# Query and receptance groups of a decoder step: high and low parts of the 64 own tokens side by side in one operand

## The edit

The 64 own tokens' high parts and low parts are copied by GpSimd side by side into one operand of 128 columns (own_pairs). One product with the high weights then gives high times high in partitions 0 to 63 and low times high in 64 to 127; a second, with the 64 high columns, adds high times low weights. So a group block has 8 products instead of 12. The column of the sample token, and for r that of token 447, no longer go through TensorE's groups: VectorE multiplies the raw fp32 weights of each block by one input column and adds them up (edge_products, four per q block and eight per r block, ahead of the block's in_low). When a group is turned, a product with a doubled identity adds its two halves, and small products sum the edge accumulators over the partitions.

```diff
@@ buffers @@
+        edge = early("edge_cols", [128, KT, 2])
+        own2 = [nc.alloc_sbuf_tensor_at(f"own_pairs{n}", [128, KT, 2 * CH], f32r, offset=at)
+                for n, at in enumerate((past_prep + 4 * TOK * 4, rkv_at + 4 * TOK * 4, past_prep))]
...
@@ block.gpsimd @@
+                def pairs_of_own(n, ks):
+                    for y, src in enumerate((ah, al)):
+                        pool.tensor_copy(own2[n][:, ks, y * CH:y * CH + CH], src[:, ks, OWN0:SEQ]).then_inc(own_done, 1)
...
+                for c in range(4):
+                    ks = slice(4 * c, 4 * c + 4)
+                    pool.wait_ge(x_in[c], 16)
+                    for y, n in enumerate((OWN0 - 1, SEQ)):
+                        pool.tensor_tensor(edge[:, ks, y:y + 1], x[:, ks, n:n + 1],
+                                           vt[:, VEC["g_mix"] + 4 * c:VEC["g_mix"] + 4 * c + 4].unsqueeze(2), ALU.mult).then_inc(edge_done, 1)
+                for c in range(4):
+                    pool.wait_ge(xh_done, 4 * c + 4)
+                    pool.wait_ge(xl_done, 4 * c + 4)
+                    pairs_of_own(0, slice(4 * c, 4 * c + 4))
                 add_squares(pool, 1)
+                pool.wait_ge(sq_done, KT)
+                pairs_of_own(1, slice(0, KT))
+                pool.wait_ge(PR.sem, PR.at("yd"))
+                pool.wait_ge(outs, 16)
+                pairs_of_own(2, slice(0, KT))
@@ block.scalar @@
-                        act.activation(ex[0:PAIR, :], ps[0:PAIR, GROUP_BANK[g], :], ACT.Copy).then_inc(GT, 1)
+                        act.activation(ex[:, :], ps[:, GROUP_BANK[g], :], ACT.Copy).then_inc(GT, 1)
@@ block.vector @@
+                def edge_products(i):
...
+                    columns = (1,) if kind == "q" else (0, 1)
+                    dve.wait_ge(W.landed[W.slot[i]], 16 * W.uses[i])
+                    for y, acc in zip(columns, edge_acc[g]):
+                        for e in range(4):
+                            k = 4 * (t % 4) + e
+                            src = W.raw_of(i)[:, 512 * e:512 * e + 512]
+                            if k == 0:
+                                ins = dve.tensor_scalar(acc[:, :], src, edge[:, k, y:y + 1], None, ALU.mult)
+                            else:
+                                dve.wait_ge(edge_sum, edge_steps[0] if e else last_of[g, y])
+                                ins = dve.scalar_tensor_tensor(acc[:, :], src, edge[:, k, y:y + 1], acc[:, :], ALU.mult, ALU.add)
+                            ins.then_inc(edge_sum, 1)
...
+                def prepare_block(i):
+                    if i in group_of:
+                        if i == LAST_GROUP:
+                            dve.wait_ge(outs, 16)
+                        edge_products(i)
+                        dve.wait_ge(edge_sum, edge_steps[0])
+                    W.lo(dve, i)
...
-                W.lo(dve, 1)
-                W.lo(dve, 2)
+                dve.wait_ge(edge_done, 8)
+                prepare_block(1)
+                prepare_block(2)
                 add_squares(dve, 0)
...
-                        W.lo(dve, i + 3)
+                        prepare_block(i + 3)
@@ block.tensor, group_product @@
-                    for e in range(4):
-                        k = 4 * (t % 4) + e
-                        for n, (own, wt) in enumerate(((ah, W.hi_of(i)), (al, W.hi_of(i)), (ah, W.lo_of(i)))):
-                            mm = pe.matmul(ps[0:PAIR, GROUP_BANK[g], :], own[:, k, OWN0 - 2:TOK], wt[:, e * 512:e * 512 + 512],
-                                           start=(k == 0 and n == 0), stop=(k == KT - 1 and n == 2))
+                    own = own2[max(g - 1, 0)]
+                    pe.wait_ge(own_done, 8 if g < 2 else 6 + 2 * g)
+
+                    def high():
+                        for e in range(4):
+                            k = 4 * (t % 4) + e
+                            mm = pe.matmul(ps[:, GROUP_BANK[g], :], own[:, k, :], W.hi_of(i)[:, e * 512:e * 512 + 512],
+                                           start=(k == 0), stop=(k == KT - 1))
+                        return mm
+
+                    def low():
+                        for e in range(4):
+                            k = 4 * (t % 4) + e
+                            mm = pe.matmul(ps[AA, GROUP_BANK[g], :], own[:, k, 0:CH], W.lo_of(i)[:, e * 512:e * 512 + 512],
+                                           start=False, stop=False, skip_group_check=True)
+                        return mm
+                    for part in (low, high) if t % 4 == 3 else (high, low):
+                        mm = part()
@@ block.tensor, turned @@
+                    pe.wait_ge(edge_sum, EDGES[g])
                     for n in range(4):
-                        mm = pe.transpose(ps[:, 5, n * PAIR:n * PAIR + PAIR], ex[0:PAIR, n * 128:n * 128 + 128], C("ident")[0:PAIR, 0:PAIR])
+                        to, cs = ps[:, 5, n * PAIR:n * PAIR + PAIR], slice(n * 128, n * 128 + 128)
+                        pe.matmul(to[:, 2:2 + CH], ex[:, cs], C("ident2"), start=True, stop=True)
+                        if g >= 2:
+                            pe.matmul(to[:, 0:2], edge_acc[g][0][:, cs], C("start")[:, 0:2], start=True, stop=True)
+                        mm = pe.matmul(to[:, 2 + CH:PAIR], edge_acc[g][-1][:, cs], C("start")[:, SEQ - 1:SEQ + 1], start=True, stop=True)
```

More of the change, by code:

```diff
@@ L315, in decoder_kernel @@
         lt = early("lam_tmp", [128, 4])
+        edge = early("edge_cols", [128, KT, 2])
+        edge_done, own_done, edge_sum = sem("edge_cols_done"), sem("own_pairs_done"), sem("edge_sums")
+        own2 = [nc.alloc_sbuf_tensor_at(f"own_pairs{n}", [128, KT, 2 * CH], f32r, offset=at)
+                for n, at in enumerate((past_prep + 4 * TOK * 4, rkv_at + 4 * TOK * 4, past_prep))]
+        own_at = {0: past_prep + 4 * TOK * 4 - 2048, 1: rkv_at, 2: rkv_at + 12 * TOK * 4, 3: past_prep + 4 * TOK * 4}
+        edge_acc = [[nc.alloc_sbuf_tensor_at(f"edge_sum{g}_{y}", [128, 512], f32, offset=own_at[g] + 2048 * y)
+                     for y in range(1 if g < 2 else 2)] for g in range(4)]
         assert early.at <= past_prep
@@ L327, in decoder_kernel @@
         PAIR = OWN + 2
+        LAST_GROUP = kinds.index(("r", RT // 2))
+        EDGES = {g: 4 * sum(1 if kinds[i][0] == "q" else 2 for i in group_of if group_of[i] <= g) for g in range(4)}
         ATT_AT = {17 + h: h for h in range(HEADS - 1)} | {26: HEADS - 1}
@@ L383, in _ @@
             def _(pool):
+                def pairs_of_own(n, ks):
+                    for y, src in enumerate((ah, al)):
+                        pool.tensor_copy(own2[n][:, ks, y * CH:y * CH + CH], src[:, ks, OWN0:SEQ]).then_inc(own_done, 1)
                 pool.dma_start(ids_raw[:, :], pages.to_broadcast([128, PAGES])).then_inc(ids_in, 16)
-                add_squares(pool, 1)
+                pool.wait_ge(vt_in, 16)
+                for c in range(4):
[8 more added lines that the diff above has]
+                    pairs_of_own(0, slice(4 * c, 4 * c + 4))
+                add_squares(pool, 1)
+                pool.wait_ge(sq_done, KT)
[3 more added lines that the diff above has]
+                pairs_of_own(2, slice(0, KT))
             @block.scalar
@@ L494, in attention @@
                     did(dve.tensor_scalar(diag[:, :], C("ident2"), sclc, None, ALU.mult), f"diag{h}")
+                def edge_products(i):
+                    kind, t = kinds[i]
+                    g = group_of[i]
+                    columns = (1,) if kind == "q" else (0, 1)
[10 more added lines that the diff above has]
+                            ins.then_inc(edge_sum, 1)
+                            edge_steps[0] += 1
+                            last_of[g, y] = edge_steps[0]
+                edge_steps, last_of = [0], {}
+                def prepare_block(i):
[5 more added lines that the diff above has]
+                    W.lo(dve, i)
                 def prepared():
```

## The computation

```python
h = _rmsnorm(x, lp['norm_mix_g'])
pin = h @ lp['w_in']                       # x: (tokens, 2048)
pr = pin[..., :RWKV_PROJ]                  # r, k, v and three lora inputs
pq = pin[..., RWKV_PROJ:RWKV_PROJ + DA_DIM]
pk = pin[..., RWKV_PROJ + DA_DIM:RWKV_PROJ + 2 * DA_DIM]
pv = pin[..., RWKV_PROJ + 2 * DA_DIM:]
# _rwkv7_group: every column is mixed with that of the token before
p_prev = jnp.concatenate([prev_row[:, None, :], p[:, :-1]], axis=1)
ps = p + (p_prev - p) * lp['mu']
...
o = attend(q, k, v, lam)
x = x + jnp.concatenate([y_r, y_d], axis=-1) @ lp['w_o']
x = x + _cross_attend(_rmsnorm(x, lp['norm_cross_g']), mem_k, mem_v, lp['w_cq'], lp['w_co'])
hf = _rmsnorm(x, lp['norm_ffn_g'])
x = x + (jax.nn.silu(hf @ lp['w_gate']) * (hf @ lp['w_up'])) @ lp['w_down']
```

## The kernel as it stood

| | |
|---|---|
| median of 3 runs | 1560.51 us (1550.96 to 1575.89) |
| the profiled execution's own time | 1553.28 us |
| its span on the slowest core | 1551.5 us (cores 1539.5 to 1551.5) |
| TensorE busy | 1439.8 us (93%) |
| VectorE busy | 946.5 us (61%) |
| ScalarE busy | 723.4 us (47%) |
| GpSimd busy | 104.6 us (7%) |
| chain that ended last | PE 30%, DMA 15%, DVE 3% |

### Its profile

The page is one execution under the profiler, slowest core; times in us unless marked ns, Lnnn a source line. Parts: engine busy times, 40 slices in busy tenths (PEclk is TensorE's granted clock), DMA queues, the critical chain, the costliest instruction groups (busy, mean ns, idle before and its releaser), DMA issues.

```text
span 1551.5 us, 26880 instructions; the slowest of 8 cores (1539.5 to 1551.5 us)
## 1 busy us (share of the span) xinstructions
PE 1439.8 (93%) x11928; PEld 1113.7 (72%) x11928; DVE 946.5 (61%) x1031; ACT 723.4 (47%) x695; POOL 104.6 (7%) x110
## 2 busy tenths in 40 slices
PE   5899999999999859999899999998989999999997
PEld 4799999999998538888798887764545555555553
DVE  5533332354544556777675555564878878787776
ACT  5432222222211455555454444354667666666665
POOL 0100000000000622334100000000000000000000
PEclk9899999899999769999999999999989999999999
DMA  8144212533331960000178686688999999999994
GB/s 271 61 157 159 71 71 82 122 124 123 113 125 49 285 200 13 3 3 4 59 255 278 243 293 220 215 283 300 323 336 340 339 343 341 343 335 344 334 345 163
DMA packets 52971, 312.97 MB, mean 202 GB/s; under 512 B 7268, under 2 KB 11508, under 8 KB 18678
## 3 DMA queue, kind: packets, MB, share of 16 engines
q1 hardware_dynamic: 48216, 294.47, 55.8%
q0 software_dynamic: 4640, 16.79, 3.4%
HBM read 305.42 MB, written 5.81 MB: 201 GB/s over the span
## 4 chain that ended last, share of the span: by engine, by line
PE 30%; DMA 15%; DVE 3%; ACT 2%; issue 1%; DVEq 0%; ACTq 0%
DMA post_raw<-w 15%; PE ps L1750 9%; PE ps L1940 6%; PE ps L1813 6%; PE ps L1828 6%; DVE post_low L231 2%; ACT post_high L227 1%; PE ps L1881 1%; PE ps L1898 0%; PE ps L1773 0%; DVE q_tokens L1700 0%; DVE x_tokens L1596 0%; PE ps L1849 0%; PE ps L1783 0%; DVE gate_sigmoid L1726 0%
## 5 line engine op out<-in xcount | busy, mean ns | idle before, releaser
L231 DVE TENSOR_TENSOR post_low<-post_raw,post_high 128x2048 fp32r<-128x2048 f32 x212 | 482.2, 2289 | 117.5 <-ACT post_high L227 116.7
L227 ACT ACTIVATE post_high<-post_raw 128x2048 fp32r<-128x2048 f32 x212 | 404.4, 1916 | 262.4 <-DMA post_raw<-w 140.4
L231 DVE TENSOR_TENSOR in_low<-in_raw,in_high 128x2048 fp32r<-128x2048 f32 x50 | 114.5, 2292 | 202.3 <-ACT in_high L227 202.3
L644 PE MATMUL ps<-h_hi,in_high 128*128 128x256 f32 (+2 forms) x1072 | 220.3, 286 | 17.0 <-DVE h_lo L519 15.5
L644 PE MATMUL ps<-h_hi,in_low 128*128 128x256 f32 (+2 forms) x1072 | 220.9, 286 | 0.0
L644 PE MATMUL ps<-h_lo,in_high 128*128 128x256 f32 (+2 forms) x1072 | 219.1, 285 | 0.0
L227 ACT ACTIVATE in_high<-in_raw 128x2048 fp32r<-128x2048 f32 x50 | 95.7, 1915 | 262.9 <-DMA in_raw<-w 262.9
L644 PEld LDWEIGHTS ps<-h_hi,in_high 128*128 128x128 f32 x1072 | 170.7, 193 | 19.6 <-DVE in_low L231 17.4
L644 PEld LDWEIGHTS ps<-h_hi,in_low 128*128 128x128 f32 x1072 | 168.2, 192 | 6.5 <-issue 6.5
L644 PEld LDWEIGHTS ps<-h_lo,in_high 128*128 128x128 f32 x1072 | 168.2, 192 | 0.0
L1940 PE MATMUL ps<-post_high,act_hi 128*65 128x512 f32 x352 | 98.9, 403 | 12.2 <-DVE post_low L231 9.4
(11 more groups left out here) (319 smaller groups left out, 1958.2 us busy)
## 6 DMA issues: line engine op xcount, KB each, us to landing
post_raw<-w SPq DMA_DIRECT2D x212, 1024.0 KB, 24.4
in_raw<-w SPq DMA_DIRECT2D x50, 1024.0 KB, 5.6
k_v_lora<-xt SPq DMA_DIRECT2D x4, 1028.0 KB, 15.2
mem<-memt SPq DMA_DIRECT2D x1, 2048.0 KB, 8.9
mk_o<-mem_keys SPq DMA_DIRECT2D x1, 2048.0 KB
cached_mem_keys<-mkc SPq DMA_DIRECT2D x1, 2048.0 KB, 15.3
cached_mem_values<-mvc SPq DMA_DIRECT2D x1, 2048.0 KB, 21.2
mv_o<-mem_values SPq DMA_DIRECT2D x1, 2048.0 KB
```

What stands on the lines that cost most here:

```text
L227: act.activation(self.hi_of(i), self.raw_of(i), ACT.Copy).then_inc(self.hi_done, 1)
L231: dve.tensor_tensor(self.lo_of(i), self.raw_of(i), self.hi_of(i).bitcast(f32), ALU.subtract).then_inc(self.lo_done, 1)
L644: mm = pe.matmul(ps[:, 2 * (turn[i] % 2) + s, 0:m], wt[:, k * 128:k * 128 + 128], at[:, k, a:a + m], start=(n == 0), stop=(n == len(steps) ...
```

## Expected

TensorE was taken to bound the kernel where the change acts. Gross gain 14.8 us, minus 2.8, 0.9, 1.4 and 5.8 us, net about 4 us: 1555 us predicted, within 1545 and 1570, 94% for within 2%.

## Measured

Run time stayed within half a per cent, up by 0.42%.

Over 20 runs of each kernel the changed one took 1560.37 us (median) and the kernel before 1552.79 us; the ratio is 1.0042, with a 95% interval of 1.0028 to 1.0056, about 6.5 us. Runs in which a whole die was slower, at a lower clock, are left out of every ratio and every mean here. The 1560.51 us that stood in the table of before came from three runs and was too high, so that 1555 us, meant as a gain, would itself have been a small loss.

The account below looks back on a forecast made before the run.

Parts of the forecast that it names:

- TensorE bounds the stage: Input projection, 35 to 500 us: TensorE has only a few waits, and VectorE's edge products mostly fit into its idle time.
- the saving per block: 16 group blocks: 192 products with 512 moving columns become 128, saving 0.93 us per block, 14.8 us gross.
- The wider stationary operand: Group-block products: 128 stationary columns expected at the same pace as 68, 396 ns against 0.39 to 0.40 us.
- the last block of a group: Before the turning: a shorter block only lengthens the wait for exps in three of four groups; minus 2.8 us.
- The price of the turning: At group ends: fp32 products and edge columns add 1.1 us per query group, 1.8 us per receptance group; minus 5.8 us.
- the second query block: Near the start: edge sums go ahead of in_low, TensorE starts 2.2 us later; 0.5 us lost, not 0.9 won; minus 1.4 us.
- The way to the other side: Longer waits near 57 us hold TensorE at the low clock, and VectorE delays in_low; ten late microseconds, 1567 us.
- VectorE's eight sums in a receptance block: Receptance blocks: eight dependent VectorE sums delay in_low; part of the ten late microseconds that would give 1567 us.

## Looking back

### Why the prediction was wrong

The forecast was a gain of about 4 us; the change costs 0.42% (1.0028 to 1.0056), about 6.5 us. The time of 1560.37 us lies inside the stated range, but the direction is the opposite one, and a term was missing from the sum. The main cause is TensorE's clock. At the end of a group of four weight blocks TensorE waits for ScalarE's copy of the group's sums and then turns them with a row of narrow products. The change made this wait longer and the row of narrow products too, so that TensorE dropped from 2.4 to 1.2 GHz at 20 of 24 such places where it had dropped at none. A core spent 17.1 us more at half clock in the input projection, which loses 8.5 us, while the stage grew by 6.1 us. By this difference the change without its clock loss gains 2.4 us in the stage; with ScalarE's copy issued first in both kernels, the changed one ended the stage 2.3 us earlier (495.2 against 497.5 us). Added up from its parts, 14.8 us of products are saved, and 7.7 us of turning, 3.2 us of longer waits for the copy, 2.7 us of a longer wait near the start and the 8.5 us of clock are lost: 7.3 us, where 6.1 were measured.

That the wait is a trigger was shown from both sides. With ScalarE's copy issued ahead of the making of a high part that waits for its DMA, in the changed kernel, no wait was left, and on the six cores of the profiled run that weren't slowed otherwise the clock fell at 2 of 18 such places; there the stage ended 11.7 us earlier. Over all eleven runs the time was that of the kernel before (ratio 1.0004, 0.9971 to 1.0036); in six of them two cores had a lower clock, and in the other five the mean core span was 1539.9 us instead of 1543.8. With only the turning moved earlier in the kernel before, so that its waits were 1.6 us longer in the mean, the clock fell at 21 of 24 and the mean span grew by 7.4 us (ratio 1.0050, 1.0035 to 1.0065). In its profiled run the stage ended 9.3 us later, with 4.8 us more of waiting and 5.5 us lost to half pace per core.

Point by point:

- That TensorE bounds the stage was right, and so was the saving per block: 192 products with 512 columns became 128 at the same pace, and a group block went from 2.78 to 1.86 us, 0.92 us less where 0.93 was forecast. The wider stationary operand cost nothing (395 ns for a product with 128 columns, 394 with 64).
- That the last block of a group gives nothing (2.8 us taken off), because the wait for the copy only gets longer, was right as far as it went: over three waits of a core the sum grew from 2.3 to 5.4 us in the mean. The step that failed is the next: the longer wait was booked as costing just the block's gain, and the clock behind it was put at nothing. It costs more, because the clock falls, by 3.4 or 6.8 us at half pace each time, 14.5 us per core in three turnings or 7.3 us of time.
- The price of the turning was put too low: 5.8 us forecast. Without waits ahead of it, it takes 1.70 us in a query group and 2.59 us in a receptance group, against 0.21 us for the four transposes in the same state; that is 2 times 1.49 and 2 times 2.38, 7.7 us. Each small product with 2 columns takes its own 0.2 us pair of records, however little it computes, where the forecast comes to 0.14 to 0.16 us each.
- At the start the forecast had TensorE 2.2 us later at the second query block, with 1.4 us lost. The wait there grew from 4.5 to 7.2 us in the mean over the cores, and the low clock from 30 to 70 us grew by 4.3 us per core, 2.1 us of time. With most of VectorE's sums taken off, this wait was 5.0 us, and the kernel was at 1.0031 (1.0000 to 1.0061).
- The way to the other side that was named, a low clock held longer by a wait, is what happened, but it was looked for near 57 us only, where the clock was low already, and not at the turnings, where it was about to fall. Its other half, that VectorE's eight sums in a receptance block hold up TensorE, hardly happened: in the changed kernel only one core waited over 1 us for a low part behind 70 us, 1.15 us.
- The sum and the forecast don't fit together either: 4 us off 1560.51 us are 1556.5 us and not 1555. The 20 runs put the kernel before at 1552.79 us, below both.

The Trainium skill, on the page TensorE: Matmul & The Clock Gate, section "HAM oscillation — how this bites in real kernels", describes a loop whose pieces each end in a wait for a DMA, after which the array is back at half rate and the next piece starts cold, every time. The traces here agree: in the kernel before with its turning moved earlier, waits of 1.6 to 3.4 us had a fall of the clock in 21 of 22 cases, and the pairs of products behind started 0.43 us apart instead of 0.24. They add that a wait isn't always needed: in the changed kernel with ScalarE's copy first, where TensorE had none, the clock fell at four of eight turnings of a receptance group, 2.6 us of narrow products.

What stays open: how much of the loss at the turnings is the longer wait's and how much the longer turning's. With the turning put 0.96 us later in the changed kernel the falls halved (10 of 24) at a ratio of 1.0016 (0.9995 to 1.0037); with the transposes of the kernel before repeated until the turning was 1.5 us longer, 10 of 24 fell. Either alone does part of it.

### What to carry to other kernels

When work is taken off TensorE ahead of a wait that something else ends, the wait grows, and this is not neutral: look up the granted clock behind every wait of a microsecond or more, and behind every long row of narrow products, and price the change with half pace there. An in-order engine that holds a small copy behind a large one still waiting for its data makes such a wait. Issuing the copy first brought the end of this stage forward by 11.7 us in the changed kernel and by 3.3 us in the kernel before; in the whole time the kernel before gained 0.11% (ratio 0.9989, 0.9977 to 1.0002), which the interval doesn't tell from nothing. Pieces that are cheap to compute but many, like products with 2 columns, are to be priced by the count.

### What the runs showed of the hardware

- With the turning moved earlier, the clock fell at 21 of 22 waits of 1.6 to 3.4 us with a turning of 0.3 us behind them, and in the kernel before at none of five waits of 1.5 to 1.9 us; the two ranges overlap, and what decides between them is open. With a turning of 1.7 to 2.6 us behind them, waits of 0.2 to 0.9 us were sometimes enough, and with one of 2.6 us no wait at all in four of eight cases. A fall lasted 3.4 us, or 6.8 us, in nearly all cases.
- With ScalarE's copy issued first in the changed kernel, two cores of a die had a granted clock of 0.81, between the two levels, in the profiled run, and in five more runs two cores had a mean clock of 0.95 instead of 0.97. In the profiled one it lasted from 64 to 203 us, with pairs of products 0.27 us apart. Core 6:

```profile
90.00:100.00 10.00, 10.00 (x70) 9.46 (x69) 4.87 (x7) 2.51 (x2) 0.00 (x0) 0.81 0.59 209
100.00:110.00 10.00, 10.00 (x71) 9.54 (x71) 6.04 (x6) 1.92 (x1) 0.00 (x0) 0.81 0.01 3
```

  The Trainium skill, TensorE: Matmul & The Clock Gate, section "Seeing it yourself", tells of a peak-current limit that takes a whole die to 13/16 of its clock, 81.2%. The figure agrees with the 0.81 here, but only two of the four cores of the die had it.
